# The LRU convolution's own tap: GpSimd reading the copy in SBUF, in place of ScalarE reading PSUM

### Which function is being tuned?

```python
def causal_depthwise_conv(u, w):          # out_t = sum_k w[k] * u_{t-(K-1)+k}
    ...
    out = up[:, 0:s, :] * w[0]
    for k in range(1, k_width):
        out = out + up[:, k:k + s, :] * w[k]

def rg_lru_mixer(x_in, conv_w, conv_b, w_a, b_a, w_i, b_i, lam):
    u = causal_depthwise_conv(x_in, conv_w) + conv_b
    ...
    r = jax.nn.sigmoid(... uh, w_a ... + b_a)
    i = jax.nn.sigmoid(... uh, w_i ... + b_i)
    log_a = RG_LRU_C * r * jax.nn.log_sigmoid(lam)
    a = jnp.exp(log_a)
    mult = jnp.sqrt(-jnp.expm1(2.0 * log_a))
    drive = mult * (i * u)
    _, h = lax.associative_scan(_lru_combine, (a, drive), axis=1)

xn = rms_norm(x, ln_g)
b_gate, c_gate, x_conv, g_conv, x_lru, g_lru = split(xn @ w_in)
y = concat(headnorm(short_conv) * silu(g_conv), headnorm(h) * silu(g_lru))
out = rms_norm(x + y @ w_out, final_g)
```

### What does the change do?

GpSimd makes the own tap from the copy in `l1`, one half at a time, ahead of its halo save; ScalarE's `tap_x` goes. TensorE's release of an X bank asks for the copy alone. On GpSimd the save of the scan's last column (`save_h`) moves from the end of its stage to behind the taps and the halo save of the next.

```diff
...
@@ -273,6 +273,19 @@
         if m:
             h.wait_ge(p_HL, u - 8 + 1)
         h.tensor_copy(out=l1[:, 0:3], in_=HL[:, j, 0:3]).then_inc(p_HX, 1)
+
+    def tap_x(h, u, i):
+
+        j = u % 8
+        h.wait_ge(a_X, 2 * u + i + 1)
+        if u == 0 and i == 0:
+            h.wait_ge(d_par, 16)
+        if u >= 2 and i == 0:
+            h.wait_ge(a_H2, u - 1)
+            h.wait_ge(v_HM, u - 1)
+            h.wait_ge(p_HS, u - 1)
+        h.tensor_scalar(out=l2[u % 2][:, half(i)], in0=l1[:, 3 + i * H:3 + (i + 1) * H], scalar1=PW(j, P_LW + 3),
+                        scalar2=PW(j, P_LB), op0=ALU.mult, op1=ALU.add).then_inc(p_U, 1)
 
     def save_x(h, u):
         j = u % 8
@@ -325,7 +338,11 @@
             if 1 <= u < NU:
                 halo_x(h, u)
             if u < NU:
+                tap_x(h, u, 0)
+                tap_x(h, u, 1)
                 save_x(h, u)
+            if 1 <= u <= NU:
+                save_h(h, u - 1)
             if u == 0:
                 pow_in(h, 8)
             if out_of(u) is not None:
@@ -339,7 +356,6 @@
                 cast_w(h, u + 2)
                 if u < 8:
                     load_wout(h, u)
-                save_h(h, u)
 
 
     def proj(h, u, q):
@@ -355,9 +371,7 @@
             ub, qb = (u, q - 4) if q >= 4 else (u - 1, q + 8)
             kb, ib = order_of(ub)[qb]
             n = 2 * ub + ib + 1
-            if kb == "X":
-                h.wait_ge(a_X, n)
-            h.wait_ge({"X": a_U, "XC": a_XC, "CC": v_CX, "GL": a_SL, "GC": a_SC, "BB": v_Y}[kb], n)
+            h.wait_ge({"X": a_X, "XC": a_XC, "CC": v_CX, "GL": a_SL, "GC": a_SC, "BB": v_Y}[kb], n)
         b = bank[q % 4]
         kk = KINDS.index(kind)
         last = None
@@ -494,17 +508,6 @@
             h.wait_ge(p_HL, u)
         h.activation(out=l1[:, 3 + i * H:3 + (i + 1) * H], in_=pbank(u, "X", i), func=AF.Copy).then_inc(a_X, 1)
 
-    def tap_x(h, u, i):
-
-        j = u % 8
-        h.wait_ge(e_proj["X"], 2 * u + i + 1)
-        if u >= 2 and i == 0:
-            h.wait_ge(a_H2, u - 1)
-            h.wait_ge(v_HM, u - 1)
-            h.wait_ge(p_HS, u - 1)
-        h.activation(out=l2[u % 2][:, half(i)], in_=pbank(u, "X", i), func=AF.Identity, scale=PW(j, P_LW + 3),
-                     bias=PW(j, P_LB)).then_inc(a_U, 1)
-
     def copy_xc(h, u, i):
         h.wait_ge(e_proj["XC"], 2 * u + i + 1)
         if u >= 1 and i == 0:
@@ -609,16 +612,12 @@
         for u in range(NU + 9):
             if u == 0:
                 copy_x(h, u, 0)
-                tap_x(h, u, 0)
                 copy_xc(h, u, 0)
                 copy_x(h, u, 1)
-                tap_x(h, u, 1)
                 copy_xc(h, u, 1)
             elif u < NU:
                 copy_x(h, u, 0)
                 copy_x(h, u, 1)
-                tap_x(h, u, 0)
-                tap_x(h, u, 1)
             if 1 <= u <= NU:
                 sq_h(h, u - 1)
                 ln_c(h, u - 1, 0)
@@ -659,7 +658,7 @@
         j = u % 8
         if k == 1:
             h.wait_ge(a_X, 2 * u + 2)
-            h.wait_ge(a_U, 2 * u + 2)
+            h.wait_ge(p_U, 2 * u + 2)
             h.wait_ge(p_HX, u + 1)
         else:
             h.wait_ge(v_U, 4 * u + k - 1)
```

More of the change, by code:

```diff
@@ L106, in build_program @@
     e_R, e_I, e_NC, e_NL, e_T, e_O, e_g = (sem("e_" + k) for k in ("R", "I", "NC", "NL", "T", "O", "g"))
-    (a_X, a_U, a_XC, a_SL, a_SC, a_TR, a_TI, a_A, a_A2, a_Y2, a_LM, a_M, a_LC, a_RC, a_H2, a_LL, a_RL, a_SQ, a_par, a_g) = (
-        sem("a_" + k) for k in ("X", "U", "XC", "SL", "SC", "TR", "TI", "A", "A2", "Y2", "LM", "M", "LC", "RC", "H2", "LL",
+    (a_X, a_XC, a_SL, a_SC, a_TR, a_TI, a_A, a_A2, a_Y2, a_LM, a_M, a_LC, a_RC, a_H2, a_LL, a_RL, a_SQ, a_par, a_g) = (
+        sem("a_" + k) for k in ("X", "XC", "SL", "SC", "TR", "TI", "A", "A2", "Y2", "LM", "M", "LC", "RC", "H2", "LL",
                                 "RL", "SQ", "par", "g"))
@@ L114, in build_program @@
                                 "OS", "F", "par", "gw"))
-    (p_one, p_ini, p_gw, p_HX, p_HL, p_HA, p_HC, p_HS, p_PI, p_PO) = (
-        sem("p_" + k) for k in ("one", "ini", "gw", "HX", "HL", "HA", "HC", "HS", "PI", "PO"))
+    (p_U, p_one, p_ini, p_gw, p_HX, p_HL, p_HA, p_HC, p_HS, p_PI, p_PO) = (
+        sem("p_" + k) for k in ("U", "one", "ini", "gw", "HX", "HL", "HA", "HC", "HS", "PI", "PO"))
     d_par, d_idb, d_nrm, d_lng, d_fg, d_gw = (sem("d_" + k) for k in ("par", "idb", "nrm", "lng", "fg", "gw"))
```

### What did one profiled run look like?

One profiled execution on the slowest core, in us unless ns is written; L12 is line 12 of the kernel. 1 busy time (PEld: TensorE's weight loads), 2 busy tenths in 40 slices (PEclk: granted clock), 3 DMA queues, 4 the chain that ended last, 5 costly groups with the idle time before them and its releaser, 6 DMA issues.

```text
span 1008.3 us, 16269 instructions; the slowest of 8 cores (1003.5 to 1008.3 us)
## 1 busy us (share of the span) xinstructions
PE 970.9 (96%) x4612; PEld 442.1 (44%) x4612; DVE 771.8 (77%) x805; ACT 757.3 (75%) x1029; POOL 147.2 (15%) x288
## 2 busy tenths in 40 slices
PE   4789999999999999999999999999999999999797
PEld 2334444444444444444444444444444444444343
DVE  4489989999778788877877877878777787777533
ACT  4299999999777788777778877778777777877311
POOL 5221121111101111211111111111100001000000
PEclk9899999999999999999999999999999999999898
DMA  8755765567345543454553345444334445421143
GB/s 215 137 105 105 138 114 106 105 125 142 90 105 105 126 106 99 90 105 107 124 125 90 102 103 105 105 105 85 73 79 79 105 105 105 83 65 33 52 157 135
DMA packets 21975, 106.86 MB, mean 106 GB/s; under 512 B 2817, under 2 KB 2945, under 8 KB 18050
## 3 DMA queue, kind: packets, MB, share of 16 engines
q0 software_dynamic: 7344, 54.79, 33.2%
q1 hardware_dynamic: 13970, 50.87, 15.0%
q10 hardware_dynamic: 576, 0.17, 0.1%
HBM read 143.83 MB, written 16.78 MB: 159 GB/s over the span
## 4 chain that ended last, share of the span: by engine, by line
PE 91%; ACT 2%; DMA 2%; DVE 2%; issue 2%; POOL 0%; SPq 0%; DVEq 0%; ACTq 0%; POOLq 0%
PE ps L365 62%; PE ps L416 22%; PE ps L383 3%; PE ps L394 1%; PE ps L389 1%; PE ps L401 1%; DMA Y<-x 1%; DMA xr<-w_gate_r 1%; DVE cB L696 0%; ACT l L586 0%; ACT junk L488 0%; ACT l L591 0%; ACT l L505 0%; ACT cA L576 0%; DVE cB L702 0%
## 5 line engine op out<-in xcount | busy, mean ns | idle before, releaser
L365 PE MATMUL ps<-xnT,wbuf 128*128 128x512 bf16 x3072 | 686.7, 380 | 5.2 <-ACT l L505 4.2
L365 PEld LDWEIGHTS ps<-xnT,wbuf 128*128 128x128 bf16 x3072 | 298.6, 98 | 364.4 <-issue 15.2
L416 PE MATMUL ps<-wout,Y 128*128 128x512 bf16 x1024 | 231.8, 382 | 4.8 <-DVE Y L728 4.8
L416 PEld LDWEIGHTS ps<-wout,Y 128*128 128x128 bf16 x1024 | 100.8, 98 | 127.8 <-issue 9.0
L667 DVE SCALAR_TENSOR_TENSOR l<-l,PAR,l 128x1024 f32<-128x1024 f32 x96 | 123.0, 1281 | 10.0 <-ACT l L505 3.2
L792 DVE TENSOR_TENSOR xr<-ps,xr 128x512 f32<-128x512 f32 x64 | 44.2, 691 | 109.3 <-PE ps L416 109.1
L586 ACT ACTIVATE l<-ps,epsb 128x512 f32<-128x512 f32 x64 | 40.5, 683 | 71.6 <-PE ps L394 71.6
L696 DVE SCALAR_TENSOR_TENSOR cB<-cA,PAR,cB 128x1024 f32<-128x1024 f32 x64 | 82.1, 1283 | 12.4 <-POOL cA L289 8.9
L267 POOL TENSOR_TENSOR sto<-sto,mhalf 128x1 f32<-128x1 f32 x32 | 31.1, 970 | 377.7 <-DVE sto L765 377.7
L747 DVE TENSOR_TENSOR_SCAN l<-l,HS 128x1024 f32<-128x1024 f32 x32 | 75.2, 2351 | 7.2 <-DVE l L739 7.2
L488 ACT ACTIVATE junk<-xr 128x1024 bf16<-128x1024 f32 x32 | 33.6, 1050 | 51.8 <-DVE xr L792 51.8
(11 more groups left out here) (69 smaller groups left out, 1041.7 us busy)
## 6 DMA issues: line engine op xcount, KB each, us to landing
wbuf<-w_in_r POOLq DMA_DIRECT2D x30, 1536.0 KB, 14.6
xr<-x SPq DMA_DIRECT2D x32, 512.0 KB, 5.3
out<-xr SPq DMA_DIRECT2D x32, 512.0 KB, 2.8
xin<-x SPq DMA_DIRECT2D x24, 512.0 KB, 3.5
Y<-x SPq DMA_DIRECT2D x8, 512.0 KB, 11.5
wout<-w_out_r POOLq DMA_DIRECT2D x8, 512.0 KB, 15.9
wbuf<-w_in_r POOLq DMA_DIRECT2D x12, 256.0 KB, 10.7
fgb<-final_g SPq DMA_DIRECT2D x1, 512.0 KB, 6.3
```

The lines of the kernel that those rows point to most:

```text
L365: last = h.matmul(b, lhsT=wbuf[s][:, kk, k, :], rhs=xnT[m % 2][:, k, half(i)], start=(k == 0), stop=(k == NK - 1))
L416: last = h.matmul(bank[b], lhsT=y_block(m, t, c), rhs=wout[:, c, half(i)], start=(c == 0), stop=(c == 15))
```

### How fast was the old version?

| what | before |
|---|---|
| time, median of 3 runs | 1008.37 us (1008.2 to 1010.18) |
| profiled execution: its time, its span | 1009.32 us, 1008.3 us |
| spans of the eight cores | 1003.5 to 1008.3 us |
| busy: TensorE, VectorE, ScalarE, GpSimd | 96%, 77%, 75%, 15% |
| granted TensorE clock, slowest core | 0.991 |
| TensorE's wait that the own tap (L505) ended, once, at 39 us | 4.2 us |
| VectorE's waits before `tap_u` (L667) that the halo copy (L275) ended, 60 to 300 us | 2.2 us, 8 times |

### What was predicted before the run?

TensorE was taken to bound the kernel, joined in stages 1 to 8 by an equally long chain. 9 us lost over eight stages, some 0.7 us back at the start: about 8 us, so 1016 us, range 1005 to 1023 us.

### Did it help?

Slower: a run takes 0.77% more time than it did.

| what | before | with the change |
|---|---|---|
| time, median of 4 runs each | 1009.12 us (1008.2 to 1010.18) | 1017.31 us (1015.04 to 1018.17) |
| ratio of the times | | 1.0077, 95% interval 1.0057 to 1.0098 |
| profiled execution: its time, its span | 1009.32 us, 1008.3 us | 1015.04 us, 1014.0 us |
| busy: ScalarE, GpSimd | 75%, 15% | 71%, 22% |
| TensorE's waits for the cast ahead of the gate matmuls | 0.5 us, 2 times | 11.3 us, 8 times |

The kernel is slower by 8.2 us, or 0.8%.

A forecast was written before the change was run, and what follows sets the result against it.

The forecast's parts named there:

- That the chain of stages 1 to 8 had no slack: Stages 1 to 8: a chain through scan, gate product, taps and cast is as long as TensorE's work; gates follow 0.15 us later.
- That the scan holds GpSimd off as the gate product does: GpSimd taps issued during VectorE's scan: expected held off, like a one-column copy lasting 1.03 us until the gate product ended.
- The other side: about 1006 us if the scan does not hold GpSimd off: Both taps finish beside the scan, the halo wait goes, about 1006 us; chance 0.17 for faster.
- The size: an estimated 0.65 us an operation, 1.1 us a stage, 9 us in eight stages: Stages 1 to 8, after the gate product: two operations 1.3 us, with hand-over 1.4, against 0.27 now.
- The start: some 0.7 us back, as TensorE waited 4.2 us there for the own tap: Kernel start: TensorE waits 4.2 us once for the first own tap; without that wait some 0.7 us come back.
- The later stages unchanged: Later stages, with output halves: VectorE has 2.70 us of slack where the taps begin, so they stay as they are.
- What ScalarE saves: Two activations of about 0.77 us leave ScalarE, but are not on the chain of stages 1 to 8.

### Why was the prediction right?

The prediction was 1016 us, slower, and the kernel took 1017.31 us, 8.2 us more than before. The main cause is the one it named: in stages 1 to 8, where no output halves leave VectorE slack, the two GpSimd operations lie on the chain that paces a stage, and they end only once VectorE's scan and gate product are over, 1.31 us behind them. VectorE waits 1.48 us a stage for them where it had waited 0.27 us for a halo, and eight stages grow from 187.0 to 196.2 us.

**That the chain of stages 1 to 8 had no slack.** Right. The prediction read it from a cast that ended 0.15 us before the gate matmuls began. TensorE's waits for that cast rose from 0.5 us, in two waits, to 11.3 us, in eight. With GpSimd's taps in the later stages only, the eight stages took 186.6 us, and cores 0 to 3 spanned 1004.2 to 1005.7 us, against 1003.5 to 1005.7 us before and 1012.5 to 1013.3 us with the change.

**That the scan holds GpSimd off as the gate product does.** Right, and it was the step on which the prediction hung its sign; it had been inferred from a one-column copy that waited for the gate product. A tap alone takes 766 ns. Issued beside the scan in a later stage, it took 1914 ns; in each of the 23 later stages of the profiled core the first tap ended 0.58 us after the scan, however long it had run (1.63 to 1.94 us). With the gate product following the scan it took 2675 ns. With the gate product moved behind VectorE's first tap, both taps ended 1.33 us after the scan rather than 2.4 us, though they took just as long once released. The Trainium skill says, in "SBUF — State Buffer", section "Who interferes with whom", that a VectorE instruction with two SBUF inputs contends with a GpSimd instruction that reads SBUF, and that issue order decides who blocks. The scan and the gate product have two such inputs, and the trace agrees that they contend: a tap of 766 ns took 1914 and 2675 ns. It does not agree on the order at the gate product: by the recorded starts the tap had begun at 160.23 us and the gate product began at 161.15, yet it was the tap that waited.

**The other side: about 1006 us if the scan does not hold GpSimd off.** Two things were wrong with this rival. With the change a pair of taps began at 185.06 us, and by an estimate from 766 ns a tap it would, unheld, have run to 186.59, beside the gate product that began at 185.69; so even if the scan held nothing off, the taps would not both have been done beside it. And the wait for the halo copy, whose end was to bring the gain, was worth almost nothing: without it, and with the taps on ScalarE, stages 1 to 8 took 187.1 us (reading SBUF) or 186.6 us (reading PSUM), against 187.0 us before.

**The size: an estimated 0.65 us an operation, 1.1 us a stage, 9 us in eight stages.** The operation takes 0.77 us; the estimate from a memset was too low. But a held one ends 0.56 us after the gate product, so the pair takes 1.31 us behind it, where 1.3 us had been assumed. The two misses cancelled, and that the size came out so well is luck. VectorE's waits ahead of its taps rose by 9.6 us in the eight stages, and the stages grew by 9.2 us, 1.15 us each. With ScalarE making one half and GpSimd the other, the wait was 0.73 us and the kernel took 1012.2 to 1012.4 us.

**The start: some 0.7 us back, as TensorE waited 4.2 us there for the own tap.** The amount was right, 0.6 us on the median core, but the wait named was a poor witness: in the kernel before, core 0 has no such wait, and with the change it gained as much.

**The later stages unchanged.** Right: 682.27 us from stage 8's scan to the last, in both kernels. The taps are held there as well and end 1.33 us after the scan, but that costs nothing, since VectorE idles 2.71 us for an output half before anyone needs them.

**What ScalarE saves.** It lost 39.7 us of work and no time came of it, as forecast. With the taps put back on ScalarE, from the copy in SBUF, the kernel took 1008.1 to 1009.7 us: the saving is worth nothing that can be measured, and the whole cost comes with the engine that makes the taps.

The sum by the measured terms: 9.2 - 0.6 = 8.6 us, against 8.2 us between the medians.

### What carries over to other kernels?

Work that moves to an idle engine costs what its new place in the chain costs, whatever that engine's share of busy time: ask which wait ends last at the receiver, stage by stage, since here eight stages of 32 paid everything. Before giving GpSimd an operation that reads SBUF, look at what VectorE does from the moment its input is ready; if those are operations with two SBUF inputs, as the scan and the gate product were here, count GpSimd's work from their end. A stage's slack shows in the gap between the last producer and the consumer on the pacing engine (here 0.15 us between cast and gates), and it changes with the stage's mix of work: with output halves added, the same taps cost nothing.

### What did the hardware show that was not expected?

A held GpSimd operation did not get in between the scan and the gate product: the first tap of a pair began at 160.23 us, the gate product began at 161.15, 0.08 us before the scan's recorded end, and the tap took 2675 ns. Between two VectorE operations of the short convolution of which the second needs the first, a two-column GpSimd copy did get in: it ended at 56.19 us, just behind the first of two operations of 1.28 us that began at 54.86 us.

```profile
54.86 2.67 DVE L695 SCALAR_TENSOR_TENSOR cB<-cA,PAR,cB 128x1024 f32<-128x1024 f32 x2
```

```profile
55.12 1.07 POOL L308 COPY HC<-cA 128x2 f32<-128x2 f32 x1
```

That it is the gap between dependent operations that lets GpSimd in is a reading of these rows; it was not tested by itself.
